# A hybrid decoder layer on eight cores: where two small products of pass 1 stand in TensorE's order

## The edit

In TensorE's order `mod_B` and `glu` go behind `u_1`, right in front of `ret_1`. VectorE's read of `mod_B` goes behind `front_xn` (and, in stage 0, the table step), and ScalarE's `tgl_2` behind `uT_1`. No operation is added or taken away, and every wait keeps its count.

```diff
 pe_program, pass 1
                     qkT_1(T - 1)
+                vg_1(T)
+                if T >= 1:
+                    scores_1(T - 1)
+                if T >= 2:
+                    retT_1(T - 2, 4)
+                u_1(T)
                 if T in MB_IT:
                     mod_B(MB_IT[T], T)
                 if 13 <= T <= 16:
...
                     glu(0, T - 13, 7)
-                vg_1(T)
-                if T >= 1:
-                    scores_1(T - 1)
-                if T >= 2:
-                    retT_1(T - 2, 4)
-                u_1(T)
                 if T >= 1:
                     ret_1(T - 1)
 act_program, pass 1
-                if 13 <= T <= 16:
-                    tgl_2(T - 13, 7)
                 vb_1(T)
                 tg_1(T)
                 if T >= 2:
                     retT_1(T - 2, 4)
                 uT_1(T)
+                if 13 <= T <= 16:
+                    tgl_2(T - 13, 7)
 dve_program, pass 1
                     inputs_S5(s_begun(T - 1))
-                if T in MB_IT:
-                    mod_B(MB_IT[T])
                 if T == PD + 2:
                     decode_S5(True)
...
                     out_weights_im(1)
                     assert steps[0] == N_CL, steps
+                if T in MB_IT:
+                    mod_B(MB_IT[T])
                 if s_begun(T - 1) is not None:
                     scan_S5(s_begun(T - 1))
```

## What the kernel has to compute

```
mod = silu(c) @ w_ada + b_ada                    # sh1, sc1, gt1, sh2, sc2, gt2
h = rms_norm(x, norm1_g) * (1 + sc1) + sh1
q, k, v, g, u, gate_r, gate_s = split(h @ w_in)
ret = rms_normalize(retention(rotary(q), rotary(k), v)) * silu(g)
ssm = gelu(s5(u)); ssm = ssm * sigmoid(ssm @ w_glu)
merged = sigmoid(gate_r) * (ret @ w_br) + sigmoid(gate_s) * (ssm @ w_bs)
x = x + gt1 * (merged @ w_out)
h2 = rms_norm(x, norm2_g) * (1 + sc2) + sh2
x = x + gt2 * (relu(h2 @ w_up) ** 2 @ w_down)
```

## The kernel as it stood

| | before |
|---|---|
| median of 3 runs | 1188.07 us |
| profiled execution: time | 1190.95 us |
| profiled execution: span of the slowest core | 1189.4 us (cores 1175.5 to 1189.4) |
| TensorE busy | 1036.4 us (87%) |
| VectorE busy | 536.7 us (45%) |
| ScalarE busy | 399.7 us (34%) |
| GpSimd busy | 259.1 us (22%) |

### Its profile

One profiled execution on the slowest core, in us unless ns is written; L12 is line 12 of the kernel. 1 busy time (PEld: TensorE's weight loads), 2 busy tenths in 40 slices (PEclk: granted clock), 3 DMA queues, 4 the chain that ended last, 5 costly groups with the idle time before them and its releaser, 6 DMA issues.

```text
span 1189.4 us, 31754 instructions; the slowest of 8 cores (1175.5 to 1189.4 us)
## 1 busy us (share of the span) xinstructions
PE 1036.4 (87%) x12388; PEld 764.2 (64%) x12388; DVE 536.7 (45%) x1032; ACT 399.7 (34%) x880; POOL 259.1 (22%) x266
## 2 busy tenths in 40 slices
PE   0529577788979689999999999899999999999997
PEld 0416244454654578888888886577777777777773
DVE  4514666577687546774544431223333222232222
ACT  1204448745654324444344441122112222211110
POOL 2713533443444323432222220000000000000000
PEclk9959888887998889999999999999999999999999
DMA  9992347964593947334975599512222221122100
GB/s 173 173 173 77 90 92 144 198 138 83 126 190 77 163 114 183 108 115 141 220 189 154 137 178 216 124 46 81 81 83 80 78 66 63 63 69 71 59 28 35
DMA packets 115922, 139.21 MB, mean 117 GB/s; under 512 B 53032, under 2 KB 74152, under 8 KB 115776
## 3 DMA queue, kind: packets, MB, share of 16 engines
q0 software_dynamic: 26608, 45.62, 24.1%
q1 hardware_dynamic: 84272, 84.88, 24.0%
q10 hardware_dynamic: 4896, 6.69, 1.7%
HBM read 144.23 MB, written 38.54 MB: 154 GB/s over the span
## 4 chain that ended last, share of the span: by engine, by line
PE 73%; DVE 8%; DMA 7%; issue 4%; POOL 3%; another core or an unknown queue 2%; SPq 1%; ACT 1%; DVEq 0%; POOLq 0%; ACTq 0%
PE PS L1061 17%; PE PS L1075 17%; PE PS L954 5%; PE PS L914 5%; PE PS L932 5%; DMA arena<-w_down 4%; PE PS L641 3%; PE PS L621 3%; PE PS L980 3%; PE PS L999 2%; DVE arena L1431 2%; DMA arena<-xin 2%; PE PS L651 2%; PE PS L1091 1%
## 5 line engine op out<-in xcount | busy, mean ns | idle before, releaser
L1061 PEld LDWEIGHTS PS<-arena 128*128 128x128 bf16 x4352 | 244.3, 98 | 3.5
L1061 PE MATMUL PS<-arena 128*128 128x128 bf16 x4352 | 245.8, 219 | 0.0
L1075 PE MATMUL PS<-arena 128*128 128x512 bf16 x960 | 209.5, 379 | 0.0
L1075 PEld LDWEIGHTS PS<-arena 128*128 128x128 bf16 x960 | 93.3, 98 | 110.0
L1390 ACT ACTIVATE arena<-PS 128x512 bf16<-128x512 f32 x136 | 77.7, 594 | 125.6 <-PE PS L1061 85.7
L1147 ACT ACTIVATE arena<-PS,arena 128x128 bf16<-128x128 bf16 x256 | 93.1, 481 | 71.0 <-PE PS L595 55.6
L2209 POOL TENSOR_TENSOR arena<-arena 128x1 f32<-128x1 f32 x17 | 9.3, 549 | 477.0 <-DVE arena L1963 465.3
L1929 DVE TENSOR_TENSOR arena<-arena 128x512 bf16<-128x512 bf16 x136 | 56.4, 423 | 113.2 <-ACT arena L1390 112.2
L1956 DVE TENSOR_TENSOR arena<-PS,arena 128x1024 f32<-128x1024 f32 x16 | 19.6, 1224 | 187.4 <-PE PS L1075 171.2
L1398 ACT ACTIVATE arena<-arena 128x1024 bf16<-128x1024 f32 x16 | 16.9, 1057 | 253.0 <-DVE arena L1959 253.0
L641 PE MATMUL PS<-arena 128*128 128x512 bf16 x272 | 67.0, 403 | 22.4 <-DMA arena<-w_in 22.4
(11 more groups left out here) (200 smaller groups left out, 1519.5 us busy)
## 6 DMA issues: line engine op xcount, KB each, us to landing
arena<-xin SPq DMA_DIRECT2D x34, 512.0 KB, 7.1
x1d<-arena SPq DMA_DIRECT2D x17, 512.0 KB, 4.4
arena<-x1d SPq DMA_DIRECT2D x17, 512.0 KB, 4.4
arena<-w_in POOLq DMA_DIRECT2D x4, 2048.0 KB, 28.2
arena<-w_ada POOLq DMA_DIRECT2D x8, 1024.0 KB, 11.6
arena<-w_up POOLq DMA_DIRECT2D x8, 1024.0 KB, 12.5
arena<-w_down POOLq DMA_DIRECT2D x4, 2048.0 KB, 44.7
yout<-arena SPq DMA_DIRECT2D x16, 512.0 KB, 2.9
```

Of the source, the lines that this page charges most:

```text
L1061: ins = e.matmul(bank(2 + i % 4)[:, fi * 128:(fi + 1) * 128], lhsT=wup[k][:, f * 128:(f + 1) * 128], rhs=hT2[T % 2][:, k, :], start=k == 0 ...
L1075: ins = e.matmul(bank(b + hf), lhsT=hid2[T % 2][:, f, :], rhs=wdn(f)[:, hf * 512:(hf + 1) * 512], start=i == 0, stop=i == 31)
```

## On the chip

The edit cost 0.97% of the run time.

The change makes the kernel slower: 1201.26 us against 1191.38 us (medians of six runs of each, taken in turn), a ratio of 1.0097 with a 95% interval of 1.0076 to 1.0118. The ratios here and in the experiments are of the fast runs alone, so they differ a little from the quotients of the medians, and the granted clock of single cores varies among these runs too: the executions in which every core was granted 0.94 or more have medians of 1188.7 us for the kernel before, 1200.0 us after the change and 1185.6 us in the last experiment.

A forecast was written before the change was run, and what follows sets the result against it. It took TensorE's wait for VectorE's retf in stages 2 to 5 to lie on the chain that ended last, with VectorE limiting the gain. The sum was 8 - 2.5 = 5.5 us of gain, for 1182.5 us, between 1177 and 1188.5.

The forecast's parts named there:

- the waits in front of the modulation (24.5 us): Stages 2 to 5: TensorE idles in four waits for VectorE's retf to read bank 7; v and g run inside.
- this takes 2 us off each of stages 2 to 5, 8 us in all: Stages 2 to 5: filling TensorE's waits gains 2 us each, 8 us in all; the rest becomes waiting for VectorE.
- stages 6, 7, 10 and 11 lose 2.5 us: No wait to fill there; retention products wait for the block's eviction, 0.8 us each in about three stages, 2.5 us lost.
- the gating in stages 13 to 16 is worth nothing: Stages 13 to 16: the gating product loses its 4.0 us of waits, but VectorE sets the pace, so no change.
- The path to a slower kernel that it named: Late eviction waited for in all twelve stages, over 1 us each, stages 2 to 5 win nothing: 1195 us; slower: 0.09.

The follow-up runs named there:

- the last experiment: The changed kernel with VectorE's modulation read ahead of the normalisation and the 4 MB load issued in stage 7 instead of 6: 1185.87 us against 1195.62, ratio 0.9932.

## Review

### Why the prediction was wrong

The prediction was 1182.5 us, a gain of 5.5 us on the 1188.07 us known then; the kernel became slower by about 1%, 1201.26 us against 1191.38. The main cause is that VectorE's read of the modulation block was put behind its normalisation of tile T+2. That instruction waits for GpSimd, so the retention products, which can't write bank 7 before the read, now wait for GpSimd too. Where a 4 MB load of decode states is issued one stage later in both kernels, moving that one read ahead of the normalisation takes the ratio to the kernel before from 1.0068 to 0.9932; with the load at its old place the same move takes it from 1.0097 to 1.0038.

- That the waits in front of the modulation (24.5 us) would be filled by the v and g products: right. They are gone after the change; 9.0 us of waiting for the same release are left in front of the transposes, which it had foreseen.
- That this takes 2 us off each of stages 2 to 5, 8 us in all: this is the step that failed. The prediction priced the rotary work at 3.6 us, listed the mask, the gate and the normalisation behind it without a price, and didn't ask what they wait for. The normalisation waits 2.1 us in stages 2, 3, 4 and 7 on every core, for GpSimd's reciprocal root, which stands behind two rotary steps of GpSimd. In stage 4, on core 0, the read came 8.2 us after the start of the rotary work: 3.6 us for that, 2.1 us for the wait, and the rest mostly for the three operations, the normalisation itself slowed from 0.75 to 1.24 us. TensorE idled 4.1 us and then ran 3.1 us at a granted clock of 0.50. The kernel before hid this wait in stages 2 to 4: VectorE waited for TensorE's scores there (2.0 us in stage 4), and by then the root was ready. Once v and g ran earlier, the scores did too, and the root came last. Stages 2 to 5 came out 0.9 us longer in all (74.1 us against 73.2, mean of the cores), not 8 us shorter. With the read ahead of the normalisation and the 4 MB load a stage later they took 66.8 us, a gain of 6.4. So 8 us was about the size of what the reordering of TensorE can win when the read doesn't stall; but the prediction had put the read behind the normalisation, as the diff does, and for that order the term was wrong, sign included.
- That stages 6, 7, 10 and 11 lose 2.5 us: they lost 3.5 us, of which 1.9 in stage 7, where the normalisation waits as well (TensorE idled 4.7 us there on core 0). The sign was right and the size near, in part by luck: stages 6, 10 and 11 lost 1.6 us, and the rest is stage 7's wait for GpSimd, which it had not counted.
- That the gating in stages 13 to 16 is worth nothing: right. Moved alone, it gave 1.0000 (0.9964 to 1.0036); the modulation moved alone gave 1.0090 (1.0055 to 1.0125).
- The path to a slower kernel that it named, "the eviction, now late in VectorE's order", waited for in all stages and nothing won in stages 2 to 5, is what happened in the modulation's stages: the retention products waited for the read in all eight of them (26.3 us on the slowest core). The loss was larger than its 1195 us, and it had given a slower kernel a chance of 0.09.
- Not foreseen at all: the modulation's store stands ahead of the S5 loads in SyncE's order. With the later read the 4 MB load of the decode states went first on three cores, which waited 6.3 to 10.2 us in stage 8 for an S5 input. With the load a stage later that wait was gone, at a ratio of 1.0068 (1.0038 to 1.0098) instead of 1.0097 (1.0076 to 1.0118), so its own share of the loss stays unsettled. But it decides whether a gain is kept: with the read ahead alone, the kernel was 7.5 us ahead at the end of stage 6 and lost 10.0 us in stage 7 (ratio 1.0038), since ScalarE waited up to 15.5 us for S5's Toeplitz table, which was transferred beside that load.

What stays open: the 4 MB load was not moved alone in the kernel before, so part of the gain at 0.9932 could be the load's own; no core of the kernel before waited for the table or the S5 input there, so little is to be expected of it. The size of that gain is not sure either: the kernel that measured 0.9932 leaves pass 1 only 3.5 us ahead of the kernel before. And of the 2.9 us that stage 8 lost with the change, about half stands on cores that waited for no load, and its cause is not shown.

### What to carry to other kernels

When an operation moves down an engine's in-order queue, list for every instruction that it now stands behind what that one waits for, not how long it runs; a short instruction that waits for a third engine hands its wait on. A product that was moved in front of the user of its bank makes the read of it urgent, so the read must go ahead of everything that can stall. And before counting a gain, look at what else starts earlier or later with it: with the read put ahead alone, a 4 MB load went out beside a table that ScalarE needs, and the 7.5 us won by then were lost in the next stage.

### What the runs showed of the hardware

A queue of small packets nearly stood still beside a large load. With the read put ahead alone, SyncE's queue, which carried S5's table, moved 464 packets in 200 to 210 us of core 0 beside the 4 MB load, though the table was waited for until 215.7 us. With the load a stage later it moved 5486 packets in the same stretch, the table's last ones and the loads behind it. The Trainium skill, "DMA: Bandwidth & Descriptors", section "Issuing engines are not separate DMA queues", says that transfers from all engines run on the same 16 DMA engines and interleave. The trace agrees (91.1% and 9.2% of the same engines), and adds that the shares can be very uneven.

The normalisation itself (L1595, 128x1024) takes 0.75 us where GpSimd does nothing beside it (median of 128 in the trace before, on eight cores) and 1.08 us (median of 128, up to 1.25) where it runs beside GpSimd's issue of a load. Of these 128, 109 end 0.48 or 0.49 us after the end of the issue (the first one where two follow each other), whether it began 0.2 or 0.7 us before them; the other 19 took 0.75 us. That looks like waiting for the issue's end rather than like running slowly. In stage 4 after the change the normalisation took 1.24 us, which delays the read by 0.5 us more: it begins as soon as GpSimd's root is done, and GpSimd's next operation is such an issue. The Trainium skill, "SBUF — State Buffer", section "Who interferes with whom", says that VectorE in a two-port mode and GpSimd exclude each other on a shared port pair. The slower normalisations fit that; no run here took the two apart.
